# Head statistics and q/k sums on GpSimd, order of the second x block, and finishing of the last two tiles, in a hybrid decoder layer

**Trace summary.** The page is one execution under the profiler, slowest core; times in us unless marked ns, Lnnn a source line. Parts: engine busy times, 40 slices in busy tenths (PEclk is TensorE's granted clock), DMA queues, the critical chain, the costliest instruction groups (busy, mean ns, idle before and its releaser), DMA issues.

```text
span 922.3 us, 12599 instructions; the slowest of 8 cores (904.1 to 922.3 us)
## 1 busy us (share of the span) xinstructions
PE 815.7 (88%) x4168; PEld 396.8 (43%) x4248; DVE 454.6 (49%) x752; ACT 221.5 (24%) x385; POOL 331.3 (36%) x302
## 2 busy tenths in 40 slices
PE   2186999999889898789999999999999999999892
PEld 2132445444544444444455444444444444444341
DVE  0134435557656776344746884322123432266667
ACT  1110245333442234353153110011110001122221
POOL 4002223545454446321234560012321016465547
PEclk9588888888799899899999999999999999999897
DMA  9999925664011129113886992026535009854113
GB/s 181 160 169 224 209 60 90 148 119 75 24 41 47 69 92 118 43 70 65 118 115 81 147 160 25 1 69 92 77 61 69 1 24 149 102 82 96 75 47 137
DMA packets 110894, 85.96 MB, mean 93 GB/s; under 512 B 79728, under 2 KB 99440, under 8 KB 110832
## 3 DMA queue, kind: packets, MB, share of 16 engines
q0 software_dynamic: 96720, 39.33, 37.9%
q1 hardware_dynamic: 14112, 45.83, 14.3%
HBM read 116.08 MB, written 8.39 MB: 135 GB/s over the span
## 4 chain that ended last, share of the span: by engine, by line
PE 69%; DVE 8%; POOL 8%; issue 6%; DMA 5%; ACT 3%; another core or an unknown queue 1%; DVEq 0%; POOLq 0%; ACTq 0%
PE ps L592 30%; PE ps L618 12%; PE ps L355 7%; PE ps L364 6%; DMA arena<-w_in 5%; PE ps L434 5%; PE ps L372 4%; POOL arena L1129 2%; DVE arena L896 1%; PE ps L441 1%; POOL arena L1151 1%; POOL arena L1207 1%; POOL arena L1131 1%; POOL arena L1117 1%; DVE arena L973 1%
## 5 line engine op out<-in xcount | busy, mean ns | idle before, releaser
L592 PE MATMUL ps<-arena 128*128 128x512 bf16 x1378 | 308.8, 381 | 6.4 <-DVE arena L1019 4.1
L592 PEld LDWEIGHTS ps<-arena 128*128 128x128 bf16 x1408 | 138.4, 98 | 171.3 <-issue 8.9
L618 PE MATMUL ps<-arena 128*128 128x512 bf16 x691 | 153.7, 379 | 3.0 <-DVE arena L1058 2.3
L1019 DVE TENSOR_TENSOR arena<-ps,arena 128x512 bf16<-128x512 f32 x88 | 60.4, 690 | 185.6 <-PE ps L592 151.7
L771 ACT ACTIVATE arena<-ps 128x512 f32<-128x512 f32 x88 | 51.7, 593 | 280.1 <-PE ps L592 280.1
L355 PE MATMUL ps<-arena 128*128 128x512 bf16 x372 | 97.6, 415 | 9.4 <-DMA arena<-w_in 4.3
L618 PEld LDWEIGHTS ps<-arena 128*128 128x128 bf16 x704 | 68.7, 98 | 86.0 <-issue 3.7
L364 PE MATMUL ps<-arena 128*128 128x512 bf16 x370 | 93.9, 406 | 1.1
L1203 POOL TENSOR_TENSOR arena<-arena 128x1024 bf16<-128x1024 f32 x22 | 52.1, 2368 | 99.4 <-PE ps L618 99.2
L1143 POOL DMA_DIRECT2D arena<-w_gate x37 | 34.8, 940 | 130.7 <-PE ps L592 130.6
L434 PE MATMUL ps<-arena 128*128 128x512 bf16 x248 | 62.8, 401 | 7.1 <-DVE arena L911 4.4
(11 more groups left out here) (84 smaller groups left out, 810.4 us busy)
## 6 DMA issues: line engine op xcount, KB each, us to landing
arena<-x SPq DMA_DIRECT2D x32, 512.0 KB, 5.3
arena<-ada_w POOLq DMA_DIRECT2D x12, 1024.0 KB, 16.0
arena<-w_down SPq DMA_DIRECT2D x22, 512.0 KB, 4.5
arena<-w_gate POOLq DMA_DIRECT2D x37, 256.0 KB, 4.7
arena<-w_up POOLq DMA_DIRECT2D x37, 256.0 KB, 6.1
out<-arena SPq DMA_DIRECT2D x15, 512.0 KB, 2.6
arena<-w_in POOLq DMA_DIRECT2D x7, 1024.0 KB, 64.6
arena<-w_out SPq DMA_DIRECT2D x8, 512.0 KB, 5.3
```

The lines of the kernel that those rows point to most:

```text
L592: ins = e.matmul(ps[pb + gu], lhsT=wgu[w][:, gu, kc, :], rhs=h2T[b][:, kc, :], start=(kc == 0), stop=(kc == 7))
L618: ins = e.matmul(ps[pb + half], lhsT=aT[:, tb, fi, t * 128:(t + 1) * 128], rhs=wd_s[:, fi, half * 512:(half + 1) * 512], start=(fi == 0), ...
L1019: e.tensor_tensor(out=aT[:, b, fi, :], in0=ps[2 * (k % 2) + 1], in1=sgate[k % 4], op=ALU.mult).then_inc(s["dve_a"], 1)
```

**Starting point.**

- time, median of 2 runs: 946.15 us (941.47 to 950.83)
- profiled execution, its own time: 923.81 us
- its span, slowest core (all cores 904.1 to 922.3): 922.3 us
- TensorE busy (granted clock of this core, mean): 815.7 us, 88% (0.928)
- VectorE busy: 454.6 us, 49%
- ScalarE busy: 221.5 us, 24%
- GpSimd busy: 331.3 us, 36%
- chain that ended last: TensorE, VectorE, GpSimd, DMA: 69%, 8%, 8%, 5%

**Reference program.**

```python
mod = silu(c) @ ada_w + ada_b            # shift_m, scale_m, gate_m, shift_f, scale_f, gate_f
h = x * (1 + scale_m) + shift_m
z = h @ w_in                             # 1024 x 3584: cg, xin, bg, q, k, v, g (512 columns each)
u = cg * xin
y_conv = bg * (conv_w[0]*u[t-2] + conv_w[1]*u[t-1] + conv_w[2]*u[t])
q, k = rotary(q), rotary(k) * 128**-0.5  # 4 heads of 128
r = retention(q, k, v)                   # chunks of 128 rows, decayed state carried on
r = (r - mean) * rsqrt(var + eps)        # per head and row
mix = concat(y_conv, silu(g) * r) @ w_out
x = layernorm(alpha * x + gate_m * mix)
h = x * (1 + scale_f) + shift_f
ff = (silu(h @ w_gate) * (h @ w_up)) @ w_down   # 1024 -> 2816 -> 1024
out = layernorm(alpha * x + gate_f * ff)
```

**Modification.**

1. Per-head negated mean times rstd moves from VectorE to GpSimd (`nmean`, then `nmr`), and GpSimd does both q/k sums before the gate product; VectorE does both rotations in a row. The product of w_out with the gate (`fold_out`) moves to the head of the iteration, except one. The epsilon of the row norms is added from a tile.
2. TensorE transposes the second x block and does its first three convolution groups before k's projection; the rotations of k move behind them. Three kinds of loads wait for later pieces of w_in.
3. In the second norm the centering of tile n-1 comes after the add of tile n. The last two tiles are centered, scaled and shifted on VectorE by halves of 512 columns, and stored by halves.

```diff
             for t in range(4):
                 e.wait_ge(s["dve_u"], t + 1)
                 proj_first(t, 0, 4 + t).then_inc(s["pe_qk"], 1)
-            e.wait_ge(d_win[4], 16)
-            for t in range(4):
-                e.wait_ge(s["dve_yc"], t + 1)
-                proj_first(t, 1, t).then_inc(s["pe_qk"], 1)
 
             e.wait_ge(s["d_x"], 128)
             for dc in range(8):
-                e.wait_ge(s["dve_rb"], dc + 1)
-                x_group(dc, (dc + 4) % 8)
+                if dc < 4:
+                    e.wait_ge(s["dve_yc"], dc + 1)
+                else:
+                    e.wait_ge(s["dve_rb"], dc - 3)
+                x_group(dc, dc)
...
             def first_gate(lo, hi):
                 e.wait_ge(d_win[6], 16)
                 for t in range(lo, hi):
-                    e.wait_ge(s["dve_h"], 4 + t + 1)
+                    e.wait_ge(s["dve_rb"], 4 + t + 1)
                     proj_first(t, 3, t).then_inc(s["pe_vg"], 1)
 
             for it in FILL[0][0]:
                 fill(it)
+            e.wait_ge(d_win[4], 16)
+            for t in range(4):
+                proj_first(t, 1, t).then_inc(s["pe_qk"], 1)
             e.wait_ge(d_win[5], 16)
...
             def norm_heads(n):
-                e.wait_ge(s["dve_nmr"], n + 1)
+                e.wait_ge(s["pl_nmr"], n + 1)
...
-                elif p[0] == "dn" and p[1] == 2 and p[2] < NT - 1:
-                    x2_norm(p[2])
+                elif p[0] == "dn" and p[1] == 2 and 1 <= p[2] < NT - 1:
+                    x2_norm(p[2] - 1)
...
             for t in range(4):
                 rotate(t, t, 4 + t)
-            for t in range(4):
-                rotate(4 + t, t, t)
             for dc in range(4, 8):
...
             for it in FILL[0][0]:
                 gated([it])
                 fill(it)
+            for t in range(4):
+                rotate(4 + t, t, t)
...
                 head_stats(n - 1)
                 if n >= 4:
                     rotate(2 * n, n, 0)
-                if n < 4:
-                    gated(before_vg)
-                shift_heads(n - 1)
-                if n >= 4:
-                    gated(before_vg)
                     rotate(2 * n + 1, n, 1)
+                gated(before_vg)
...
+            def finish_x2(n):
+
+                e.wait_ge(s["dve_mv2"], n + 1)
+                e.wait_ge(s["pl_rstd2"], n + 1)
+                e.wait_ge(d_out[n % 4], 16 * (n // 4))
+                for half in range(2):
+                    hs = slice(half * 512, (half + 1) * 512)
+                    xh = xn3[n % 4][:, hs]
+                    e.scalar_tensor_tensor(out=xh, in0=R[n][:, hs], scalar=l2[n % 2]["mv"][:, 0:1], in1=lng[:, hs], op0=ALU.subtract,
+                                           op1=ALU.mult).then_inc(s["dve_lng2"], 1)
+                    e.wait_ge(s["dve_lng2"], NT - 2 + 2 * (n - NT + 2) + half + 1)
+                    e.scalar_tensor_tensor(out=xh, in0=xh, scalar=l2[n % 2]["rstd"][:, 0:1], in1=lnb[:, hs],
+                                           op0=ALU.mult, op1=ALU.add).then_inc(s["dve_last"], 1)
...
                     if p[1] == 2:
+                        if 1 <= n < NT - 1:
+                            center_x2(n - 1)
                         e.wait_ge(s["dve_dn"], 2 * NT * 2 + 2 * n + 2)
                         if n >= 2:
                             e.wait_ge(s["pl_ve2"], n - 1)
                         stats(R[n], l2[n % 2], s["dve_bn2"], s["dve_mv2"], n)
-                        center_x2(n)
-            e.wait_ge(s["pl_rstd2"], NT)
-            e.wait_ge(s["dve_lng2"], NT)
-            for half in range(2):
-                xh = xn3[(NT - 1) % 4][:, half * 512:(half + 1) * 512]
-                e.scalar_tensor_tensor(out=xh, in0=xh, scalar=l2[(NT - 1) % 2]["rstd"][:, 0:1], in1=lnb[:, half * 512:(half + 1) * 512],
-                                       op0=ALU.mult, op1=ALU.add).then_inc(s["dve_last"], 1)
+            finish_x2(NT - 2)
+            finish_x2(NT - 1)
...
             def head_rstd(n):
                 e.wait_ge(s["dve_mv"], n + 1)
-                e.tensor_tensor(out=ve, in0=mv[:, :, 1], in1=eps4, op=ALU.add).then_inc(s["pl_ve"], 1)
+                e.tensor_tensor(out=ve, in0=mv[:, :, 1], in1=eps4, op=ALU.add)
+                e.tensor_tensor(out=nmean, in0=mv[:, :, 0], in1=mone, op=ALU.mult).then_inc(s["pl_ve"], 1)
                 e.wait_ge(s["pl_ve"], n + 1)
                 e.wait_ge(s["act_rn"], 4 * n)
                 e.tensor_tensor(out=rstd, in0=ve, in1=mhalf, op=ALU.pow).then_inc(s["pl_rstd"], 1)
+                e.wait_ge(s["pl_rstd"], n + 1)
+                e.tensor_tensor(out=nmr, in0=nmean, in1=rstd, op=ALU.mult).then_inc(s["pl_nmr"], 1)
...
+            def fold_out(kc):
+                e.wait_ge(s["d_wst"], 16 * (kc + 1))
+                e.wait_ge(s["dve_ada"], 2)
+                e.tensor_tensor(out=wout[:, kc, :], in0=wstage, in1=G_m, op=ALU.mult).then_inc(s["pl_wout"], 1)
+
             for n in range(1, NT):
+                if n in (4, 5, 6, 7, 9, 10, 11):
+                    e.wait_ge(s["pe_trqk"], n)
+                    fold_out(n - 4)
                 e.wait_ge(s["dve_u32a"], n)
                 e.tensor_tensor(out=U32, in0=U32, in1=gL4.unsqueeze(2).to_broadcast([128, 4, 128]), op=ALU.mult).then_inc(s["pl_u32"], 1)
                 if 12 <= n < 15:
...
                 head_rstd(n - 1)
                 if n >= 4:
                     qk_add(2 * n, n, 0)
+                    qk_add(2 * n + 1, n, 512)
                 gate_mul(n - 1)
-                if n >= 4:
-                    qk_add(2 * n + 1, n, 512)
...
                 elif p[0] == "dn" and p[1] == 2:
                     n = p[2]
+                    if 2 <= n:
+                        affine_x2(n - 2)
                     rstd_row(n, l2[n % 2], s["dve_mv2"], s["pl_ve2"], s["pl_rstd2"], s["act_x2"])
-                    if n >= 1:
-                        affine_x2(n - 1)
...
             e.wait_ge(s["pe_x"], 8)
             e.wait_ge(d_win[2], 16)
             x_load(1)
+            e.wait_ge(d_win[5], 16)
             e.dma_start(out=rope[1].rearrange("p a b -> p (a b)"), in_=rope_d[1]).then_inc(d_rope[1], 16)
...
             e.wait_ge(s["pe_x"], 16)
+            e.wait_ge(d_win[6], 16)
             x_load(2)
```

More of the change, by code:

```diff
@@ L213, in build @@
     mhalf = A.alloc([4], F32)
+    mone = A.alloc([4], F32)
+    eps1 = A.alloc([1], F32)
     abT = A.alloc([48], F32)
@@ L261, in build @@
     ve = A.alloc([4], F32)
+    nmean = A.alloc([4], F32)
     rstd = A.alloc([4], F32)
@@ L295, in build @@
         "act_sc act_h act_v act_sg act_yT act_cs act_qkT act_u16 act_rn act_x1 act_h2 act_si act_x2 "
-        "dve_z dve_mod dve_h dve_ada dve_m2 dve_rb dve_nmr dve_u dve_pm dve_yv dve_yc dve_bn dve_mv dve_u32a "
+        "dve_z dve_mod dve_h dve_ada dve_m2 dve_rb dve_u dve_pm dve_yv dve_yc dve_bn dve_mv dve_u32a "
         "dve_res dve_bn1 dve_mv1 dve_nmr1 dve_lng dve_lnb dve_a dve_dn dve_bn2 dve_mv2 dve_lng2 dve_last "
-        "pl_c pl_ve pl_rstd pl_qk pl_yret pl_u32 pl_wout pl_ve1 pl_rstd1 pl_wd pl_ve2 pl_rstd2 pl_lnb2"
+        "pl_c pl_ve pl_rstd pl_nmr pl_qk pl_yret pl_u32 pl_wout pl_ve1 pl_rstd1 pl_wd pl_ve2 pl_rstd2 pl_lnb2"
     ).split()
@@ L686, in _ @@
             for dc in range(4):
-                h_evac(8 + dc, dc + 4)
+                h_evac(8 + dc, dc)
             def x1_norm(m):
@@ L886, in _ @@
                 rotate(t, t, 4 + t)
-            for t in range(4):
-                rotate(4 + t, t, t)
             for dc in range(4, 8):
                 e.wait_ge(s["pe_x"], 8 + dc + 1)
-                e.tensor_scalar(out=hT[1][:, dc, :], in0=ps[dc - 4], scalar1=modT[:, 8 + dc:9 + dc],
+                e.tensor_scalar(out=hT[1][:, dc, :], in0=ps[dc], scalar1=modT[:, 8 + dc:9 + dc],
                                 scalar2=modT[:, dc:dc + 1], op0=ALU.mult, op1=ALU.add).then_inc(s["dve_h"], 1)
@@ L958, in fill @@
                         row_stats1(it[1])
[L960 to L963, removed]
             def mask(n):
@@ L975, in head_stats @@
                 e.wait_ge(s["dve_bn"], n + 1)
+                e.wait_ge(s["pl_nmr"], n)
                 for h in range(4):
@@ L1029, in _ @@
             glu(0)
-            shift_heads(NT - 1)
             for it in FILL[16][2]:
@@ L1107, in _ @@
                 e.dma_start(out=win[:, j, :, :], in_=win_v[:, :, j * 512:(j + 1) * 512]).then_inc(d_win[j], 16)
+            e.memset(mone, -1.0)
+            e.memset(eps1, LN_EPS)
             e.memset(mhalf, -0.5).then_inc(s["pl_c"], 1)
@@ L1128, in rstd_row @@
                     e.wait_ge(normed, n - 1)
-                e.tensor_scalar(out=B["ve"], in0=B["mv"][:, 1:2], scalar1=LN_EPS, scalar2=None, op0=ALU.add).then_inc(ves, 1)
+                e.tensor_tensor(out=B["ve"], in0=B["mv"][:, 1:2], in1=eps1, op=ALU.add).then_inc(ves, 1)
                 e.wait_ge(ves, n + 1)
@@ L1174, in _ @@
                     ada_load(adal[(n + 1) % 2], d_ada[(n + 1) % 2], ADA_LATER[n + 1])
```

(12 more changed lines are left out.)

**Estimate beforehand.** TensorE, busy for 88% of the span, was taken as the bound. Start -6, retention -9 and tail -0.5 us sum to -15.5 of 923.8 profiled, 1.7%, which on 946.15 gives 930 us, range 908 to 947.

**After the run.** Change in run time: -5.3%.

The kernel after takes 871.16 us (median of 11 runs); the kernel before, measured beside it, 940.24 (10 runs). The ratio is 0.9465, with a 95% interval of 0.9416 to 0.9513: 5.3% faster. Runs in which one die was held at a lower clock are left out of this ratio.

A forecast was written before the change was run, and what follows sets the result against it.

The forecast's parts named there:

- within 2%: Whole kernel: the measured time would lie within 2% of the kernel before, chance 0.58.
- TensorE is busy for 88% of the span: Whole kernel: TensorE carries 69% of the chain; only idle time before it and work behind its last matmul can be won.
- Start: Before k's projection: transposes and convolution fill TensorE's 7.8 us wait, a later 1.7 us VectorE wait goes; -6 us.
- Retention: Iterations with projections: TensorE waits 13.0 us for the second q/k sum, which would end some 2.3 us earlier; -9 us.
- The fold ahead of the U32 product as a danger: GpSimd's iterations: more small operations and the earlier fold could make the state late by 1 us in twelve iterations.
- Tail: Last tiles on VectorE: one centering (1.28 us) leaves its path, eight half operations of about 0.7 come; about -0.5 us.
- The base: Whole kernel: -15.5 us of 923.8 profiled, 1.7%, applied to 946.15 us gives 930.

The follow-up runs named there:

- the retention part alone: Kernel before with head statistics finished on GpSimd, both q/k sums ahead of the gate product, w_out fold at the iteration's head: 888.01 us, ratio 0.9619.
- the start part alone: Kernel before with the second x block and its convolution ahead of k's projection, later loads gated: 901.2 to 904.4 us, ratio 0.9775.

**Why the prediction was wrong.**

Forecast were 930 us, range 908 to 947, with "within 2%" the likeliest; measured were 871 us, 5.3% faster. The direction was right, and the size was not.

**The main cause of the outcome** is in the retention stage: from the first to the last transposition of q and k an undisturbed core (core 0, of which all such numbers here are told) needs 243.5 us instead of 267.1, and 23.6 of its 36.5 us are won there. No single step gives it. The shift (negated mean times rstd) moved to GpSimd alone gave 1.4 us, both q/k sums ahead of the gate product alone 1.1, the w_out fold behind the transposition alone 7.2; shift and fold together gave 19.7, and all three 23.6.

What the traces show behind this is that short VectorE operations stand still beside long GpSimd ones, and that another GpSimd operation takes the place when one is moved. The shift took 1.15 us on VectorE beside q's sum, and 0.16 without it. An add of two columns in the convolution (the halo add) took 1.21 us beside k's sum. With only the order of the sums changed it took 1.22 beside the gate product, and TensorE waited 1.81 us for what VectorE does behind it, instead of 1.92 for the sum. With the fold put back at the end of GpSimd's iteration in the kernel after it took 2.85 beside the fold, and TensorE waited 3.77 us. With all three steps it takes 0.15 us in most iterations. How much of the 23.6 us this one add carries was not measured by itself. The Trainium skill, page "SBUF — State Buffer", section "🔬 SBUF: two separate sides", says that a VectorE operation with two SBUF inputs and a GpSimd operation that reads SBUF take turns on a port pair, which the one that starts first holds for its whole instruction. The trace agrees that one blocks the other: the two-column add ended at 164.47 us, the fold beside it at 164.44. It does not show the order: by the profile's start times the add had begun 0.47 us ahead of the fold.

Step by step:

- *TensorE is busy for 88% of the span, so only idle time in front of it and work behind its last matmul can be won.* Right on where, but it left out the clock behind a wait. With the fold back at the end, eight matmuls behind a wait of 3.77 us took 3.60 us instead of 1.89: the granted clock in them was 0.50, 1.2 instead of 2.4 GHz. In the retention stretch TensorE's busy time for the same 1477 matmuls fell by 6.9 us, beside 16.7 us of idle time.
- *Start: the second x block's transposes and convolution fill the wait of 7.8 us before k's projection, -6 us.* Measured -9.2 on core 0, and -8.1 with this part alone. Where the time comes from was right, and the idle time of TensorE fell by 6.1 us, as counted. The other 3.1 us are busy time, which the sum had no term for: k's 32 matmuls had taken 9.38 us behind the wait, and k's and v's 64 now take 14.0. The wait of 1.7 us for VectorE that was to go stayed, at 1.9.
- *Retention: 13.0 us of TensorE's waits for k's sum, of which -9 are won.* This is the step that failed: 23.6 us were won. First, 13.0 us were read from a core at clock 0.81, whose matmuls are slower; core 0 of the same execution shows 19.8. Second, the sum's wait was taken as the price. It is not: the order of the sums alone cut it from 19.8 to 5.0 us and shortened the retention stretch by 1.1, and undoing that order in the kernel after brought 10.4 us of waits and cost 3.9. What counts is how late the whole ring of TensorE, VectorE and GpSimd is. There the sum lacked a term for the fold's new place, worth 7.2 us alone and 20.5 beside the other two steps, and one for the clock, 6.9 us.
- *The fold ahead of the U32 product as a danger, up to 12 us.* Its sign was wrong: put back at the end of the iteration, the fold costs 20.5 us in the new order.
- *Tail: one centering less in VectorE's path, two tiles finished by halves, -0.5 us.* Net -3.7, made of two terms, neither of them foreseen. In the third hidden group 7.8 us were won, as ScalarE's scaling no longer stands ahead of silu. In the tail 4.1 us were lost, as the later centering meets GpSimd's bias add and lasts 3.31 us, not 1.28. With this part alone it was -7.8 and +4.4. The eight operations by halves were sized about rightly (0.7 forecast, 0.74 to 0.90 measured).
- *The base.* The slowest core of the kernel before, the one that the metric takes, ran 16.4 us behind core 0, with a granted clock of 0.81 from 100 to 250 us. The prediction carried this over unseen. After, no core showed it in the profiled execution. The ratio 0.9465 puts the kernel before at about 920 us beside 871; 36.5 of those 49 us are what an undisturbed core wins, and the other 12 or so are, by estimate, such cores. On another chip the kernel before took 909.98 us, median of 15 runs. What brings the stretch is open: with the retention part alone, which leaves the gap before k's projection in, the profiled execution had none, and with the start part alone, which closes it, one execution still had two cores at a mean clock of 0.93. The Trainium skill, page "TensorE: Matmul & The Clock Gate", section "Seeing it yourself", names a limit of 13/16 of the clock that takes a whole die. Here two cores of a die had 0.81 from 100 to 250 us while the other two had 0.98, and the measurement decides.

**What to carry to other kernels.**

A wait named in a profile is not the price of what releases it. When engines wait for each other in a ring, first list what else would start earlier if that wait went, and look for pairs of VectorE operations with two SBUF inputs and long GpSimd operations that would then meet. Long background work on GpSimd, here a fold of 2.35 us, is then best tied to an event at which VectorE is through with them. Two steps that give 1.4 and 7.2 us alone gave 19.7 together, so a step that measures nothing alone is not yet refuted. Waits are best read from a core without a lowered granted clock, and they have a price behind them too: after waits of 3.8 and 4.1 us the next matmuls took 1.7 us longer each time.

**What was not expected of the hardware.**

- A one-number-per-row add on GpSimd took 0.22 us alone and 1.32 beside VectorE's 128x1024 operation with two SBUF inputs. The reverse, that operation begun 0.1 us behind a GpSimd add of 128x1024, took 3.31 us for 1.28. In both the operation that began second stood still for about the whole rest of the first.
- A VectorE operation on 128x4 numbers, 0.16 us alone, took 1.15 us in all twelve iterations in which it began 0.13 us behind a GpSimd sum.
- In two kernels, the one with the shift moved alone and the one with the fold put back, the halo add has its start 0.47 us ahead of the fold's and still ends with it. In the kernel after, with the same 0.47 us between the gate product's end and the halo add, it took 0.15. The one difference seen is whether the fold was next in GpSimd's queue with nothing to wait for. Why a later start wins is not settled.
- A granted clock of 0.81 over 150 us came on two cores of one die while the other two of the die kept 0.98 in the same stretch.
